# A ring of expert weights: whole matrices of 2 MB a transfer, and three rounded buffers in place of four

**Trace summary.** The page is one execution under the profiler, slowest core; times in us unless marked ns, Lnnn a source line. Parts: engine busy times, 40 slices in busy tenths (PEclk is TensorE's granted clock), DMA queues, the critical chain, the costliest instruction groups (busy, mean ns, idle before and its releaser), DMA issues.

```text
span 1152.0 us, 15401 instructions
## 1 busy us (share of the span) xinstructions
PE 1090.1 (95%) x5621; PEld 857.6 (74%) x5621; DVE 852.2 (74%) x1208; ACT 679.1 (59%) x1003; POOL 355.0 (31%) x433
## 2 busy tenths in 40 slices
PE   5999999999879998989789999999999999999996
PEld 4999999889758877767667777777777777776664
DVE  6645354454677776767868998988989889888894
ACT  7424232231465655543477787887877877777773
POOL 2323333233421111121204424434344344222221
PEclk9999999999999999999789999999999999999998
DMA  8021030302311122324699999999999999999982
GB/s 246 2 61 50 19 92 1 92 19 92 122 12 38 73 92 92 129 92 162 251 380 377 370 378 377 369 373 376 368 376 380 370 370 358 369 362 364 371 318 63
DMA packets 77403, 253.64 MB, mean 220 GB/s; under 512 B 18832, under 2 KB 43408, under 8 KB 52752
## 3 DMA queue, kind: packets, MB, share of 16 engines
q1 hardware_dynamic: 70160, 235.85, 54.8%
q0 software_dynamic: 7168, 16.79, 6.2%
HBM read 240.03 MB, written 20.97 MB: 227 GB/s over the span
## 4 chain that ended last, share of the span: by engine, by line
PE 47%; DMA 7%; DVE 4%; ACT 2%; issue 1%; POOL 0%; POOLq 0%; ACTq 0%; DVEq 0%
PE banks L2120 9%; PE banks L2122 9%; PE banks L2121 9%; DMA raw<-in_w_gate 6%; PE banks L2141 4%; PE banks L2143 4%; PE banks L2139 4%; PE banks L2096 2%; PE banks L1656 1%; PE banks L1657 1%; PE banks L1658 1%; PE banks L1686 1%; PE banks L2105 1%; DVE wlo L2040 1%; PE banks L1797 1%
## 5 line engine op out<-in xcount | busy, mean ns | idle before, releaser
L2040 DVE TENSOR_TENSOR wlo<-raw,whi 128x2048 fp32r<-128x2048 f32 x190 | 427.8, 2286 | 49.4 <-ACT whi L1989 49.2
L1989 ACT CAST whi<-raw 128x2048 fp32r<-128x2048 f32 x188 | 353.9, 1911 | 31.5 <-DMA raw<-in_w_gate 19.6
L2120 PE MATMUL banks<-whi,rT_hi 128*96 128x512 f32 x512 | 206.6, 404 | 6.2 <-DVE wlo L2040 5.1
L1971 POOL DMA_INDIRECT out<-y_sb,table_i x32 | 151.6, 4736 | 195.8 <-ACT y_sb L2007 191.0
L2122 PE MATMUL banks<-whi,rT_lo 128*96 128x512 f32 x512 | 203.0, 396 | 0.0
L2121 PE MATMUL banks<-wlo,rT_hi 128*96 128x512 f32 x512 | 201.8, 394 | 0.0
L2120 PEld LDWEIGHTS banks<-whi,rT_hi 128*96 128x96 f32 x512 | 83.0, 162 | 40.6 <-DVE wlo L2040 6.1
L2122 PEld LDWEIGHTS banks<-whi,rT_lo 128*96 128x96 f32 x512 | 82.9, 162 | 36.3
L2121 PEld LDWEIGHTS banks<-wlo,rT_hi 128*96 128x96 f32 x512 | 83.4, 163 | 31.6
L1962 POOL DMA_INDIRECT rows<-xn_rows,table_i x30 | 48.1, 1604 | 185.7 <-PE banks L2096 178.1
L871 ACT ACTIVATE qk_sq<-banks 128x256 f32<-128x256 f32 x32 | 12.3, 384 | 128.8 <-PE banks L1514 128.8
(11 more groups left out here) (250 smaller groups left out, 2059.6 us busy)
## 6 DMA issues: line engine op xcount, KB each, us to landing
raw<-in_w_gate SPq DMA_DIRECT2D x64, 1024.0 KB, 21.7
raw<-in_w_up SPq DMA_DIRECT2D x64, 1024.0 KB, 22.6
raw<-in_w_down SPq DMA_DIRECT2D x64, 1024.0 KB, 22.0
c_raw<-in_w_in SPq DMA_DIRECT2D x12, 512.0 KB, 3.9
q_raw<-in_w_in SPq DMA_DIRECT2D x12, 512.0 KB, 6.1
x_stage<-in_x SPq DMA_DIRECT2D x8, 512.0 KB, 6.4
wo_raw<-in_w_out SPq DMA_DIRECT2D x2, 2048.0 KB, 8.3
h_sb<-in_x SPq DMA_DIRECT2D x8, 512.0 KB, 4.7
```

Of the source, the lines that this page charges most:

```text
L1971: pool.indirect_dma_start(out=s.out_rows, out_offset=bass.IndirectOffsetOnAxis(ap=s.table_i[:, e:e + 1], axis=0), in_=s.y_sb[e % 2][:], in ...
L1989: act.copy(s.w_hi[i % HI][:], s.raw[i % RING][:]).then_inc(s.hi_ready, 1)
L2040: dve.tensor_tensor(s.w_lo[i % RING][:], s.raw[i % RING][:], s.w_hi[i % HI][:].bitcast(F32), ALU.subtract).then_inc(s.lo_ready, 1)
L2120: pe.matmul(o, s.rT_hi[e % 2][:, c, :], hi[:, c4, :], start=(c == 0), stop=False)
```

**Starting point.**

- median of 3 runs: 1155.66 us
- profiled execution: 1153.77 us, span 1152.0 us
- TensorE busy: 1090.1 us (95%)
- VectorE busy: 852.2 us (74%)
- ScalarE busy: 679.1 us (59%)
- first hardware queue: 70160 packets, 235.85 MB
- transfers of expert blocks: 3 x 64 of 1024 KB, 21.7 to 22.6 us from issue to landing (median)
- ScalarE's waits for gate blocks, in total: 19.6 us, 14 times, all after 984 us

**Computes.**

```python
def layer(x):                                   # x: 1 x 1024 x 1024 float32
    h = x + concat(diff_attention(rmsnorm(x)), short_conv(rmsnorm(x))) @ w_out
    return h + hier_moe(rmsnorm(h))

def expert_block(xb, e):                        # the rows that chose expert e
    return (silu(xb @ w_gate[e]) * (xb @ w_up[e])) @ w_down[e]

# hier_moe: best of 4 groups, top 2 of its 8 experts, outputs weighted and summed
```

**Change tried.** Gate, up and down are each loaded by one transfer of 2 MB into two neighbouring stages of a ring of 16, once both stages have been used; the blocks of an expert are now gate, gate, up, up, down, down. The first 16 blocks still come one by one, block 7 as one more early one. The `w_hi` buffers are 3. The activation of gate waits for the second block of an expert in place of the third, and ScalarE's roundings ahead of the expert stage are three in place of four and partly after other waits.

```diff
-EARLY = ((), (0,), (1,), (2,), (3, 4), (5,), (6,), ())
+EARLY = ((), (0,), (1,), (2,), (3, 4), (5,), (6,), (7,))
-RING = 15
-HI = 4
+RING = 16
+HI = 3
...
+        pair_at = [8 + 16 * ((k + 4) % (RING // 2)) for k in range(RING // 2)]
+        raw2 = [at(f"raw_pair{k}", pair_at[k], [P, 2, 2048]) for k in range(RING // 2)]
+        raw = [raw2[r // 2][:, r % 2, :] for r in range(RING)]
...
-                rows_of = (w_gate, w_up)[q % 2][0, bass.ds(e, 1)].rearrange("a (p c) n -> p (a c) n", c=KC)
-                eng.dma_start(buffer[:].rearrange("p (c n) -> p c n", c=4),
-                              rows_of[:, 4 * (q // 2):4 * (q // 2) + 4, :]).then_inc(done, 16)
+                rows_of = (w_gate, w_up)[q // 2][0, bass.ds(e, 1)].rearrange("a (p c) n -> p (a c) n", c=KC)
+                eng.dma_start(buffer.rearrange("p (c n) -> p c n", c=4),
+                              rows_of[:, 4 * (q % 2):4 * (q % 2) + 4, :]).then_inc(done, 16)
...
+        def load_pair(eng, i):
+
+            e, q = ORDER[i]
+            w, c = ((w_gate, KC), (w_up, KC), (w_down, FC))[q // 2]
+            eng.dma_start(raw2[i % RING // 2][:].rearrange("p a (c n) -> p (a c) n", c=c // 2),
+                          w[0, bass.ds(e, 1)].rearrange("a (p c) n -> p (a c) n", c=c)).then_inc(loaded[i % RING], 16)
+
+        def landing(i):
+
+            return loaded[i % RING if i < RING else i % RING // 2 * 2]
...
-    CONV_KEYS = (7, 11)
+    CONV_KEYS = (8, 12)
...
-            act.wait_ge(pv_done, SLOTS_2)
+            act.wait_ge(mc_ready, NT)
             split_hi(0)
             exponent_gates(NT - 1)
             exponent_top(NT - 1)
-            act.wait_ge(mc_ready, NT)
             split_hi(1)
+            act.wait_ge(s.table_summed, 1)
             split_hi(2)
-            act.wait_ge(s.table_summed, 1)
-            split_hi(3)
...
-        for i in range(RING, len(ORDER)):
-            sp.wait_ge(s.used, i - RING + 1)
-            s.load_tile(sp, i)
+        for i in range(RING, len(ORDER), 2):
+            sp.wait_ge(s.used, i + 1 - RING + 1)
+            s.load_pair(sp, i)
...
         def activate(e):
-            act.wait_ge(s.used, PLACE[e, 2] + 1)
+            act.wait_ge(s.used, PLACE[e, 1] + 1)
...
-            o = ps[0:SLOTS, gate_banks(e) + q % 2, :]
+            o = ps[0:SLOTS, gate_banks(e) + q // 2, :]
             for c4 in range(4):
-                c = 4 * (q // 2) + c4
+                c = 4 * (q % 2) + c4
```

More of the change, by code:

```diff
@@ L236, in layer_kernel @@
         h_rstd = at("h_rstd", 206.875, [P, 2])
-        raw = [at(f"raw{r}", 8 + 8 * ((r + 8) % RING), [P, 2048]) for r in range(RING)]
-        w_lo = [at(f"wlo{r}", 8 + 8 * ((r + 8) % RING), [P, 2048], F32R) for r in range(RING)]
-        w_hi = [at(f"whi{k}", 128 + 8 * k, [P, 2048], F32R) for k in range(HI)]
+        pair_at = [8 + 16 * ((k + 4) % (RING // 2)) for k in range(RING // 2)]
+        raw2 = [at(f"raw_pair{k}", pair_at[k], [P, 2, 2048]) for k in range(RING // 2)]
+        raw = [raw2[r // 2][:, r % 2, :] for r in range(RING)]
+        w_lo = [at(f"wlo{r}", pair_at[r // 2] + 8 * (r % 2), [P, 2048], F32R) for r in range(RING)]
+        w_hi = [at(f"whi{k}", 136 + 8 * k, [P, 2048], F32R) for k in range(HI)]
         rows = [at(f"rows{b}", 160 + 4 * b, [SLOTS, KC, P]) for b in range(2)]
@@ L294, in load_part @@
             if q < 4:
-                rows_of = (w_gate, w_up)[q % 2][0, bass.ds(e, 1)].rearrange("a (p c) n -> p (a c) n", c=KC)
-                eng.dma_start(buffer[:].rearrange("p (c n) -> p c n", c=4),
-                              rows_of[:, 4 * (q // 2):4 * (q // 2) + 4, :]).then_inc(done, 16)
+                rows_of = (w_gate, w_up)[q // 2][0, bass.ds(e, 1)].rearrange("a (p c) n -> p (a c) n", c=KC)
+                eng.dma_start(buffer.rearrange("p (c n) -> p c n", c=4),
+                              rows_of[:, 4 * (q % 2):4 * (q % 2) + 4, :]).then_inc(done, 16)
             else:
                 rows_of = w_down[0, bass.ds(e, 1)].rearrange("a (p c) n -> p (a c) n", c=FC)
-                eng.dma_start(buffer[:].rearrange("p (c n) -> p c n", c=2),
+                eng.dma_start(buffer.rearrange("p (c n) -> p c n", c=2),
                               rows_of[:, 2 * (q - 4):2 * (q - 4) + 2, :]).then_inc(done, 16)
@@ L334, in layer_kernel @@
         s.load_tile, s.load_part = load_tile, load_part
-        s.landed, s.used = landed, used
+        s.landed, s.landing, s.load_pair, s.used = landed, landing, load_pair, used
         s.at, s.in_slot, s.entry, s.places_a, s.chosen_a = at, in_slot, entry, places_a, chosen_a
@@ L983, in split_hi @@
             def split_hi(i):
-                act.wait_ge(s.loaded[i], s.landed(i))
-                act.copy(s.w_hi[i][:], s.raw[i][:]).then_inc(s.hi_ready, 1)
+                act.wait_ge(s.landing(i), s.landed(i))
+                act.copy(s.w_hi[i][:], s.raw[i]).then_inc(s.hi_ready, 1)
             square_x(0)
@@ L1334, in split_lo @@
                 dve.wait_ge(s.hi_ready, i + 1)
-                dve.tensor_tensor(s.w_lo[i % RING][:], s.raw[i % RING][:], s.w_hi[i % HI][:].bitcast(F32),
+                dve.tensor_tensor(s.w_lo[i % RING][:], s.raw[i % RING], s.w_hi[i % HI][:].bitcast(F32),
                                   ALU.subtract).then_inc(s.lo_ready, 1)
@@ L1986, in split_hi @@
             if i >= HI:
-                act.wait_ge(s.loaded[i % RING], s.landed(i))
+                act.wait_ge(s.landing(i), s.landed(i))
                 act.wait_ge(s.used, i - HI + 1)
-                act.copy(s.w_hi[i % HI][:], s.raw[i % RING][:]).then_inc(s.hi_ready, 1)
+                act.copy(s.w_hi[i % HI][:], s.raw[i % RING]).then_inc(s.hi_ready, 1)
         def round_rows(e, n):
@@ L2111, in gate_up @@
                 pe.wait_ge(rT_lo_ready, 2 * e + 1)
-            if q == 2:
+            if q == 1:
                 pe.wait_ge(rT_lo_ready, 2 * e + 2)
@@ L2293, in body @@
             for c in range(KC):
-                pe.wait_ge(spare_loaded[c // 4], i * 32 + 32)
                 for g in range(2):
-                    w = s.raw[2 * (c // 4) + g][:].rearrange("p (c n) -> p c n", c=4)
+                    pe.wait_ge(spare_loaded[g], i * 32 + 32)
+                    w = s.raw[2 * g + c // 4].rearrange("p (c n) -> p c n", c=4)
                     ins = pe.matmul(ps[0:SLOTS, g, :], s.spare_xT[:, c, :], w[:, c % 4, :], start=(c == 0), stop=(c == KC - 1))
@@ L2305, in body @@
                 pe.wait_ge(spare_loaded[2], i * 32 + 32)
-                w = s.raw[4 + c // 2][:].rearrange("p (c n) -> p c n", c=2)
+                w = s.raw[4 + c // 2].rearrange("p (c n) -> p c n", c=2)
                 for n in range(2):
```

**Estimate beforehand.** TensorE was taken to set the expert stage's pace, with late transfers costing about 3.6 us. Half to all of that won, less 0.6 us, some 2 us under 1155.66, gave 1153.5 us, 8 times in 10 between 1150 and 1159.5.

**Outcome.** The edit hardly moved the run time (+0.29%).

The kernel after takes 1160.74 us (median of 7 runs, 1157.58 to 1163.36) against 1156.20 us before (7 runs, 1154.83 to 1157.74): ratio 1.0029, 95% interval 1.0016 to 1.0042. By that ratio it is 0.29% slower; the two medians alone stand 0.39% apart. So the two traces stand 9.3 us apart where the medians stand 4.5 us apart: they show the kinds of loss, and together more than the usual amount.

A forecast was written before the change was run, and what follows sets the result against it.

The forecast's parts named there:

- 3.6 us of late transfers: Expert stage: seven experts take 127.21 us in place of 123.6; late transfers cost about 3.6 us, all the change can win.
- 0.6 us lost at the last expert: Last expert: the later rounding pushes its silu back, costing about 0.6 us, an estimate.
- what bounds the stage: Expert stage: TensorE sets the pace at 17.66 us per expert; transfers do not quite keep up, slowly eating up the ring.
- what the fuller ring is worth: Expert stage: the ring starts one 1 MB block fuller, toward winning half to all of 3.6 us.
- the price of the pair: Expert stage: a starved TensorE waits for 1 MB more, about as much as the fuller ring gives.
- long runs of memory: Weight transfers: runs of 16 KB in place of 8 KB may make them a little faster; no size given.
- three rounded buffers do not stall TensorE: Expert stage: two blocks give 5.6 us against 4.2 us needed; if they do stall, 0.2 us per expert or more, 1162 us.
- The sum: Whole kernel: half to all of 3.6 us won, 0.6 us lost, some 2 us faster than 1155.66 us.

**Why the prediction was wrong.**

The prediction was 1153.5 us, in a range of 1150 to 1159.5, from half to all of 3.6 us of late transfers won and 0.6 us lost at the last expert. Measured were 1160.74 us, 0.29% over before.

**The main cause is that each pair of weight blocks travels and lands as one 2 MB transfer, so that its blocks are there later.** In the profiled execution TensorE stood idle for 6.4 us between 960 and 1100 us (2.3 and 5.5 us in two more executions), 1.5 us before. With nothing undone but the transfer, each pair as two of 1 MB issued at the same moment and each block awaited alone, the idle time there was 0.15 us and the kernel level with before (1155.5 us beside 1157.7, ratio 0.9990), while the 2 MB kernel was 0.29%, 0.49% and 0.44% slower on three occasions.

**Right: what bounds the stage, and what the fuller ring is worth.** TensorE sets the pace until the ring's lead, the time by which a block has landed before its first matmul, is used up. Between the 7th and the 131st of the 192 blocks the kernels differ by 0.1 us in 364.6. From there to the 185th block the kernel before took 162.5 us (164.8 with three rounded buffers), and with 1 MB transfers in the ring of 16 it was 159.9 us, whether each was issued for itself or two together. These 2.6 us lie within the 1.8 to 3.6 us that were to be won. They rest on single executions, and three of the 2 MB kernel differ by 5.0 us in this stretch.

**Wrong: the price of the pair, "about as much as the fuller ring gives", the step that failed.** The prediction set the wait for 1 MB more against the sixteenth stage, took them as even, and booked half to all of the 3.6 us all the same; by its own balance only longer runs of memory were left to win that, and they won nothing (below). And the pair cost more than the ring gave: with 2 MB transfers the stretch took 163.1, 167.1 and 168.1 us, some 3 to 8 us over the 159.9. It is not the later issue that costs. Because its transfer waits for the second stage as well, the first block of a pair has 41.0 us from issue to use, exactly as before, but so it has in the kernel with two transfers issued together and awaited singly, which took 159.9 us there. Waiting for both does cost: two transfers of 1 MB issued together had brought the first block after 23.5 to 24.5 us and both after 26.7 to 27.7, and with both awaited the stretch took 163.8 and 164.3 us. In the first profiled execution of the 2 MB kernel the lead ran out 26 blocks sooner than before, and from then on TensorE ran at the pace of the landings.

**Wrong: long runs of memory "may make transfers a little faster".** Between 650 and 900 us a piece of 16 KB took 672 ns on its engine and one of 8 KB 337 ns: the same per byte. With the pair's stages moved apart, so that the 2 MB go in 8 KB pieces, the kernel was still 0.41% slower. The Trainium skill, page "DMA: Bandwidth & Descriptors", section "Rules for kernel authors", asks for 128 partitions and at least 1 MiB per DMA for bandwidth; both sizes here meet that, and the larger one won nothing.

**Open: what the single transfer of 2 MB adds to the joint landing.** On one chip the 2 MB kernel took 1161.02 us (ratio 1.0044, 1.0027 to 1.0061) and two jointly awaited transfers of 1 MB 1158.64 us (1.0014, 0.9999 to 1.0029), so the single transfer most likely costs some 2 us by itself. A transfer is only there when all its landing signals are. For 2 MB transfers issued near 860 us the last of sixteen came 27.1, 30.0 and 32.2 us after issue in three executions, which took 1156.1, 1161.1 and 1163.1 us. The Trainium skill, page "DMA: Bandwidth & Descriptors", section "Why a DMA increments its semaphore by 16 and not by 1", says that the engines of a DMA finish independently and that only the full count means landed; the traces agree, with 19 to 24 us between the first signal and the last. But two jointly awaited transfers were there as a whole after 26.7 and 27.7 us, about when the best of these was, and the 2 MB in 8 KB pieces, 0.41% slower by its times, after 26.9. So the traces do not show where the 2 us arise, nor why the last signal of a 2 MB transfer is so late in some executions.

**Right: three rounded buffers do not stall TensorE**, the way in which it was said to end slower. The kernel before with three buffers alone took 1157.24 us (ratio 0.9997), busy throughout from 600 to 900 us. The 0.6 us at the last expert were 1.1 us: rounding, silu, the product and the turn of its result came one after the other.

**Missed: the front.** The sum has no term for the added early block. It stands in the queue ahead of the last store of normalised rows, which took 7.3 to 8.8 us in all nine profiled executions with this front and 5.3 and 5.6 us in the two with the old one; by the chain of waits the gather behind it then set the start of the expert stage. No run took that block away alone. Up to the 7th block this came to 1.1 us in the profiled execution and to 0.4 to 2.5 us in seven others. Of the 2.6 us that the fuller ring wins, this and the 1.1 us at the last expert leave about 1 us, and the kernels with transfers of 1 MB, each awaited alone, came out 0.1% ahead (ratios 0.9991 and 0.9990, the intervals reaching 1.0002).

**What to carry to other kernels.**

Where a ring of buffers lives off a lead that shrinks slowly, count the time from the last landing signal to the use, not bytes per second: bigger transfers that move as many bytes can still land later, and one landing for two buffers makes the first wait for the second. Where a sum balances one term against another, book no gain for the two together: here the fuller ring and the wait for the pair were called even, and what was left to win had no row behind it. Undoing one property at a time (issue, landing, size, pieces) in the same ring tells which of them counts.

**What the runs showed of the hardware.**

- The sixteen landing signals of a 1 MB transfer lie within about 3 us early in the expert stage (5.4 to 8.0 us after issue between 600 and 620 us in the kernel before) and 20 us apart near 860 us (5.5 to 25.7), while the DMA engines' mean busy share reads 1.01 and 1.02. Six signals come early even then (the sixth after 7.4 us). The share did not tell of this spread; whether the engines with early signals had time left, the traces do not show.
- Loading 128 partitions by two transfers of 64 made the kernel 26% slower (ratio 1.2632, against 1.0049 with one transfer of 128); its pieces of 16 KB took 1155 ns in place of 672. The Trainium skill, "DMA: Bandwidth & Descriptors", "Rules for kernel authors", says that transfers to two halves of the partitions serialize and advises one of 128; the run agrees with the advice.
